# Which of the eight accumulation banks serve the logits, the sums of squares and the transposed outputs

**Profile.** The page is one execution under the profiler, slowest core; times in us unless marked ns, Lnnn a source line. Parts: engine busy times, 40 slices in busy tenths (PEclk is TensorE's granted clock), DMA queues, the critical chain, the costliest instruction groups (busy, mean ns, idle before and its releaser), DMA issues.

```text
span 3021.6 us, 46391 instructions; the slowest of 8 cores (3001.0 to 3021.6 us)
## 1 busy us (share of the span) xinstructions
PE 2921.7 (97%) x16194; PEld 1421.6 (47%) x16194; DVE 1025.4 (34%) x1722; ACT 1288.4 (43%) x2194; POOL 222.5 (7%) x269
## 2 busy tenths in 40 slices
PE   6999999999999999999999999989999999999999
PEld 3555555444444444444445555544444444444444
DVE  3344444223344422122213444442333434221111
ACT  5677776233561432134116777761426514310110
POOL 1000000001000101011100000000010010101110
PEclk9999999999999999999999999999999999999999
DMA  8422220447223889799671212212552229796953
GB/s 172 71 27 24 22 22 1 50 64 85 32 31 43 183 124 137 150 181 145 139 121 22 30 15 22 22 21 29 84 63 29 49 36 205 108 140 141 118 77 104
DMA packets 305327, 237.19 MB, mean 78 GB/s; under 512 B 43050, under 2 KB 275152, under 8 KB 305104
## 3 DMA queue, kind: packets, MB, share of 16 engines
q0 software_dynamic: 236688, 136.35, 38.7%
q1 hardware_dynamic: 67488, 97.54, 11.9%
q10 hardware_dynamic: 928, 0.35, 0.1%
HBM read 328.59 MB, written 33.55 MB: 120 GB/s over the span
## 4 chain that ended last, share of the span: by engine, by line
PE 90%; DMA 5%; ACT 2%; issue 2%; DVE 1%; POOL 0%; ACTq 0%; SPq 0%; DVEq 0%; POOLq 0%
PE bank L897 72%; PE bank_tr L897 6%; PE bank L974 4%; PE bank L957 4%; PE bank L810 3%; DMA out<-xt 1%; DMA W<-w_in 1%; DMA W<-w_ffn_out 1%; DMA out<-Q 1%; PE bank_tr L810 1%; ACT pb L1110 1%; PE bank L982 0%; PE bank L961 0%; ACT tmp L1100 0%; DVE R L1260 0%
## 5 line engine op out<-in xcount | busy, mean ns | idle before, releaser
L897 PE MATMUL bank<-R,W 128*128 128x512 bf16 x4424 | 1047.6, 381 | 24.9 <-DVE VYC L1260 7.5
L897 PEld LDWEIGHTS bank<-R,W 128*128 128x128 bf16 x4424 | 427.2, 98 | 522.0 <-issue 44.9
L1110 ACT ACTIVATE pb<-bank,bias_all,key_scale 128x512 bf16<-128x512 f32 (+3 forms) x640 | 445.0, 712 | 184.3 <-PE bank L957 111.2
L897 PE MATMUL bank<-VYC,W 128*128 128x512 bf16 (+1 forms) x1600 | 363.9, 371 | 0.8 <-DMA W<-w_br_conv 0.8
L897 PE MATMUL bank<-R,VYC 128*128 128x512 bf16 x1472 | 330.0, 380 | 2.0 <-DVE VYC L1373 2.0
L1150 ACT ACTIVATE tmp<-bank 128x512 f32<-128x512 f32 x176 | 104.9, 597 | 479.0 <-PE bank L897 478.7
L1116 ACT ACTIVATE tmp<-bank 128x512 f32<-128x512 f32 x192 | 114.6, 597 | 439.9 <-PE bank L897 437.9
L1373 DVE TENSOR_TENSOR VYC<-bank,tmp 128x512 bf16<-128x512 f32 x176 | 121.6, 691 | 464.6 <-PE bank L897 401.1
L974 PE MATMUL bank<-VYC,pb 128*128 128x129 bf16 x2176 | 227.6, 220 | 15.8 <-ACT pb L1110 14.3
L897 PEld LDWEIGHTS bank<-VYC,W 128*128 128x128 bf16 x1600 | 156.6, 98 | 179.2 <-issue 5.1
L974 PEld LDWEIGHTS bank<-VYC,pb 128*128 128x128 bf16 x2176 | 170.1, 98 | 146.9 <-issue 36.5
(11 more groups left out here) (133 smaller groups left out, 2564.6 us busy)
## 6 DMA issues: line engine op xcount, KB each, us to landing
W<-w_in POOLq DMA_DIRECT2D x62, 512.0 KB, 8.7
xt<-x SPq DMA_DIRECT2D x52, 512.0 KB, 7.9
VYC<-w_ffn_in POOLq DMA_DIRECT2D x46, 512.0 KB, 16.5
W<-w_ffn_in POOLq DMA_DIRECT2D x42, 512.0 KB, 13.6
Q<-out SPq DMA_DIRECT2D x64, 256.0 KB, 3.4
out<-Q SPq DMA_DIRECT2D x64, 256.0 KB, 3.0
W<-w_ffn_out POOLq DMA_DIRECT2D x22, 512.0 KB, 8.0
out<-xt SPq DMA_DIRECT2D x20, 512.0 KB, 8.7
```

The lines of the kernel that those rows point to most:

```text
L897: m = nc.tensor.matmul(out, lhsT=l, rhs=r, start=(i == 0), stop=(i == len(pairs) - 1))
L1110: act(out=pbs[place[step]][:, c0:512], in_=bank[place[("qk", k)]][:, c0:512], func=AF.Exp, scale=key_scales(h, j // 4)[:, j % 4:j % 4 + 1] ...
```

**Timings so far.**

| what | before |
|---|---|
| median of 3 runs | 3026.63 us (3023.16 to 3295.66) |
| the profiled execution | 3023.17 us |
| its span on the slowest core (core 2) | 3021.6 us |
| TensorE (PE) busy | 2921.7 us, 97% |
| ScalarE (ACT) busy | 1288.4 us, 43% |
| VectorE (DVE) busy | 1025.4 us, 34% |
| decay attention, first batch row, 114 to 539 us: PE busy | 412.60 of 425.00 us |
| the same stretch: ACT busy | 305.73 us |
| head 0's keys and queries, first batch row, 100 to 114 us: PE busy | 13.12 of 14.00 us |
| chain that ended last: PE's share | 90% |

**Computes.**

```python
fq = rms_norm(fq.reshape(b, s, FOX_HEADS, FOX_HEAD_DIM), fox_q_g[l])
fk = rms_norm(fk.reshape(b, s, FOX_HEADS, FOX_HEAD_DIM), fox_k_g[l])
log_f = jax.nn.log_sigmoid(ff + fox_f_bias[l])
...
logits = jnp.einsum('bhqd,bhkd->bhqk', qb, kh) * scale
logits = logits + cb[..., None] - c[:, :, None, :]
logits = jnp.where(mask, logits, -jnp.inf)
p = jax.nn.softmax(logits, axis=-1)
return jnp.einsum('bhqk,bhkd->bhqd', p, vh)
```

**Modification.** Before, logits, sums of squares of keys and queries, and transposed outputs shared banks 0, 1 and 2 in one ring (`S`), and the products had banks 5, 6 and 7 (`G`). After, the logits have banks 0 and 1, and the sums of squares and transposes take their banks from the ring of the products, which now holds banks 2, 5, 6 and 7. Nothing else differs: order of steps, tiles, loads and arithmetic are the same.

```diff
-    G_RING = ("G", (5, 6, 7))
+    G_RING = ("G", (2, 5, 6, 7))
...
         elif kind == "ss":
-            ring = {"kq": ("S", (0, 1, 2)), "mk": ("mss", (6,)), "xq": XA_RING}[k[0]]
+            ring = {"kq": G_RING, "mk": ("mss", (6,)), "xq": XA_RING}[k[0]]
...
         elif kind == "qk":
-            take(step, "bank", next_of("S", (0, 1, 2)), ("exp", k))
+            take(step, "bank", next_of("S", (0, 1)), ("exp", k))
...
         elif kind == "ytr":
-            take(step, "bank", next_of("S", (0, 1, 2)), ("yfox", k))
+            take(step, "bank", next_of(*G_RING), ("yfox", k))
```

**Predicted.** The prediction took TensorE to bound the decay attention and the key and query products ahead of it. 15 us ahead of head 0 and 15 us at changes of head make 30, less 1 for exponentials: 3056 us, range 3038 to 3070.

**After the run.** Run time went up by 1.0%.

| what | before | after |
|---|---|---|
| median of 4 runs each | 3027.72 us | 3059.97 us (3050.36 to 3347.23) |
| ratio to the kernel before, 95% interval | | 1.0101 [1.0065, 1.0137] |
| the profiled execution | 3023.17 us | 3062.66 us |
| its span on the slowest core | 3021.6 us (core 2) | 3061.1 us (core 5) |
| TensorE's waits on the normalizing multiply (`DVE R L1260`) | 7.4 us | 36.6 us |

The changed kernel is 1.0% slower, about 31 us.

A forecast was written before the change was run, and what follows sets the result against it.

The forecast's parts named there:

- The logits lose nothing with two banks: Logits in the decay attention: losing the third bank costs nothing, as the value product issued just before already waits for the exponential.
- The sequence ahead of head 0: Ahead of attention, three query products each wait 2.7 us for the multiply, less 0.6 us: 7.5 us, 15 for two batch rows.
- The change of head: At seven head boundaries per batch row, the next head's first product waits 1.1 us for the multiply: 15 us in all.
- The exponentials that would catch up: Exponentials catch up during the new pauses, which takes 1 us off the 30 us sum.
- The strongest way to the other side: The new pauses merely replace exponential waits and later product waits, and time stays at 3025 us; no separate chance given.

**Why the prediction was right.**

The main cause of the measured 1.0101 is that a query product's PSUM bank came round again too soon in the ring of four, so that TensorE stood still until the product's normalization had freed it: its waits on the normalizing multiply grew from 7.4 to 36.6 us. With head 0's products put back on three banks, the transpose between two heads kept from moving the ring, and everything else of the change kept, the kernel took 0.9979 [0.9961, 0.9997] of the time before, with 7.6 us of such waits.

- The logits lose nothing with two banks: right. The prediction argued that the exponential that frees the older bank is already waited for by the value product ahead. With that part of the change alone the time was 0.9987 [0.9973, 1.0000] of the time before, and the waits on exponentials stayed at 14.4 us (14.3 before).
- The sequence ahead of head 0, forecast at three pauses of 2.7 us less a wait of 0.6 us that goes, 7.5 us for each batch row: right in place and number, and nearly in size. The trace shows 2.69, 2.25 and 2.69 us, 7.6 us, in place of 0.6 us. That is 7.0 us each, so the term was 0.5 us too large: the second pause is shorter, because two small products of the decay stand between the sum and the product that waits. With head 0's products put back on three banks alone, 14.4 us of waits went, and the time was 1.0054 [1.0037, 1.0070] of the time before.
- The change of head, forecast at 1.1 us in seven places for each batch row: right. The trace shows six waits of 1.06 to 1.16 us (to 1.33 us in the second batch row) and one of 0.78 us. With the transpose between the heads kept from moving the ring, 15.0 us of waits went, which is the forecast 15 us.
- The exponentials that would catch up, forecast to give 1 us back: not seen. The waits on them were 14.3 to 14.8 us over the eight cores before and 13.9 to 15.0 us after.
- What the prediction left out: after the pauses ahead of head 0, the granted clock of TensorE was half for a few microseconds. On the profiled core it cost about 2.9 us in the first batch row and 3.7 us in the second, as the last section shows. With the 29.2 us of waits that makes 36 us, against 31 us by the ratio (20 to 41 by its interval). So the mechanism was right, but that the total came within 2 us of the forecast 29 us is in part luck: a term of 6.6 us was put at nothing, and the noise of the times is larger than that.

The strongest way to the other side, that the new pauses only replace waits that were there, did not come: the waits on the exponentials did not move, and the new pauses stood beside them. TensorE was 97% busy before, so there was no slack in which they could vanish.

The Trainium skill's page "Perfetto Trace Analysis", section "Matmuls", says: "Independent matmul groups should rotate through different PSUM banks so the ACT/DVE evacuation of one overlaps the next group's matmuls". The trace agrees: before the change, the product at 102.23 us ran in another bank while the multiply that frees the last query product's bank went on until 104.94 us. It adds what counts in such a rotation: one more bank, 4 for 3, made it slower by 1.0%, because the small sums and transposes also take turns.

**What to carry to other kernels.**

The distance at which a bank comes round again is to be counted in time of the work between, not in turns: a sum of 0.2 us uses up a turn like a product of 1.7 us. Ahead of a change to a ring, list for each taking what must be done before its bank is free, and look for takings that stand directly behind the start of that chain; the row of the chain's last step in the old trace gives the price. Here results with a short life and results that wait for a chain of other engines cost each other nothing in rings of their own (0.9987 of the time before, with the logits on two banks and the sums and transposes on one), or with the odd taking put on a bank that is known to be free (0.9979).

**What the runs showed of the hardware.**

Pauses of 2.7 us cost more than their length. The windows of the kernel after (us, then busy time of PE, PEld, DVE, ACT and POOL with counts, granted clock, DMA share, GB/s):

```profile
98.00:105.50 7.50, 4.81 (x27) 2.10 (x26) 2.33 (x4) 3.69 (x9) 3.14 (x4) 1.00 1.10 108
105.50:109.00 3.50, 3.50 (x15) 1.68 (x16) 0.00 (x0) 0.48 (x1) 0.00 (x0) 0.58 1.25 145
109.00:125.50 16.50, 9.84 (x54) 4.75 (x52) 4.07 (x10) 6.93 (x19) 0.00 (x0) 0.98 0.95 112
125.50:130.00 4.50, 3.58 (x17) 2.02 (x18) 0.75 (x1) 2.22 (x5) 0.00 (x0) 0.62 0.00 0
130.00:545.00 415.00, 399.96 (x2931) 223.01 (x2929) 188.09 (x398) 294.85 (x508) 11.38 (x13) 1.00 0.17 18
```

Before 105.5 us TensorE had stood for 2.69 us, and its clock then fell from 2.4 to 1.2 GHz for most of the next stretch. Ahead of the second fall, in the stretch from 125.5 us, it had stood for 2.69, 0.76 and 1.90 us; the last two of these waits were there before the change too, with a clock of 1.00. Not every such pause is followed by a fall at once: the products behind the pauses that end at 114.01 and 120.94 us took 1.89 us, as at full clock. In the heads, with their pauses of 1.1 us, the clock was 1.00. The eight matmuls at 105.45 took 2.98 us, where eight at full clock took 1.89; the two at 108.37 took 0.78 us, where they took 0.47 before; and the eight at 108.94 took 2.17 us. The two half groups of four just behind 126.4 us took 1.91 and 1.38 us in place of 1.03 each:

```profile
127.03 1.91 PE L897 MATMUL bank<-R 128*128 128x512 bf16 x4
...
129.28 1.38 PE L897 MATMUL bank<-R 128*128 128x512 bf16 x4
```

The first three lose 1.7 us together (1.09 + 0.31 + 0.28), and these two 1.2 us (0.88 + 0.35): 2.9 us in the first batch row, on top of the pauses. The small matmuls between them are not counted. With head 0's products on three banks, where those pauses are gone, the granted clock on the profiled core was 1.00 from 98 to 130 us, and the half groups there took 1.03 us. The sequence of the second batch row shows the same fall after the change: 0.91 of the full clock from 1610 to 1629 us and 0.78 from 1629 to 1640 us.

```profile
1618.65 3.33 PE L897 MATMUL bank<-R 128*128 128x512 bf16 x8 [2.69 <-DVE R L1260]
...
1633.94 2.32 PE L897 MATMUL bank<-R 128*128 128x512 bf16 x8 [2.69 <-DVE R L1260]
...
1640.78 1.91 PE L897 MATMUL bank<-R 128*128 128x512 bf16 x4
...
1643.03 1.91 PE L897 MATMUL bank<-R 128*128 128x512 bf16 x4
```

Against 1.89 us for eight and 1.03 us for four these lose 1.44, 0.43, 0.88 and 0.88 us, and the half group after them, at 1.09 us, 0.06 us: 3.7 us. The busy time agrees. Over the six cores of each profile whose trace has all 16194 matmuls, TensorE was busy 2919.5 us on the mean before the change, 2927.0 us after it, and 2920.0 us with head 0's products put back on three banks: the same work took 7.5 us longer, and 7.0 us of that went with the pauses ahead of head 0.

The Trainium skill's page "TensorE: Matmul & The Clock Gate", section "HAM oscillation — how this bites in real kernels", describes waits between bursts of matmuls that put the clock back to half rate. The trace agrees for two of the three pauses ahead of head 0 (0.58 and 0.62 in the stretches behind them), while at the changes of head no fall shows (1.00).
